# Last normalisation of a hybrid decoder layer: small tile first, part of its work on GpSimd and ScalarE

## The chip, the cores and the metric

The kernel runs on one core of one Trainium2 chip. A core has five engines that run their own instruction streams and meet at semaphores: TensorE (PE, matrix multiply; PEld is its weight load), VectorE (DVE, elementwise), ScalarE (ACT, activation functions), GpSimd (POOL, programmable cores) and SyncE (SP, which here issues the DMAs). The metric is device time in microseconds (us) of one execution.

## The reference

One inference step of one layer, for 256 prompt positions and 8 x 8 = 64 sample positions: 320 rows of width 1024. Two parallel branches (a gated linear recurrence and a gated short convolution) are merged, added to the input and normalised. Then each row goes through its 4 best of 32 experts, and a second normalisation ends the layer:

```python
def layernorm(x, g, b):
    mu = jnp.mean(x, axis=-1, keepdims=True)
    var = jnp.mean(jnp.square(x - mu), axis=-1, keepdims=True)
    return (x - mu) * lax.rsqrt(var + LN_EPS) * g + b

x = layernorm(DEEPNORM_ALPHA * x + mixed, ln1_g, ln1_b)
x = layernorm(DEEPNORM_ALPHA * x + moe_ffn(x, ...), ln2_g, ln2_b)
```

Each expert is a pair of products of 1024 x 2048 and 1024 x 1024 in float32, with a clamped SwiGLU between them. All 32 experts are used, so all their weights (about 400 MB) are read once.

## The kernel before

**Tiles.** The 320 rows are three tiles of rows on partitions, `TILES`: tile 0 and tile 1 of 128 prompt rows, tile 2 of 64 sample rows. `y_acc` (the memory of `x_tok`) holds the running sum of each tile in float32, `x1` the normalised input of the experts; in the last stage `x1` takes the output.

**Stages.** First the input projection in 56 pieces with the branches beside it, then the output projection and the first normalisation, the routing, and a long stretch of experts: each expert gathers up to 64 rows, multiplies them by weights that SyncE streams into a ring of ten slots in a fixed order, and spreads the result back over the three tiles; VectorE adds it to `y_acc` with the row's gate. The last two experts are written out by hand, after the loop.

**The order of work at the end** is written by hand in each engine's block and held together by semaphores.

- ScalarE computes the Tanh and the Copy of the last expert (`th_last`), then for the two last banks the high part of the expert's output (`y_rows`).
- TensorE makes six matmuls that spread the last expert's rows over the tiles, in two halves of the columns, in the order of `LAST_SUMS`, whose entries are (tile, first PSUM bank). Before them it waits for `c_taken` of all three tiles. Each tile's second half raises `c_done`.
- VectorE adds the last expert to `y_acc`, tile by tile in the order of `LAST_SUMS`, and lets the instruction accumulate the row's sum in `total` (`sum_ok`).
- ScalarE makes `mean` (with its sign changed) out of `total` (`mean_ok`), then squares `y_acc + mean` with an accumulated row sum in `square` (`square_ok`).
- VectorE "centres" each tile: `x1 = (y_acc + mean) * ln2g`. Ahead of the third it makes `spread = square / D + EPS` for all three tiles at once, three columns wide.
- ScalarE takes the square root (`root`), behind the third Square.
- VectorE makes the reciprocal of the root and refines it with one Newton step, four operations that each wait for the one before (`Chain`), for all three tiles at once.
- VectorE "scales" each tile: `x1 = x1 * inverse + ln2b`, and raises `out_ok`.
- SyncE waits for `out_ok` tile by tile and issues the transfer of each tile to the output.

`total`, `mean`, `square`, `spread`, `root`, `inverse` and `newton` are columns of one small tensor `mv`, one value for each row and tile. `ln2g` and `ln2b` lie in slot 2 of the ring, copied over all partitions. GpSimd builds constants at the start of the kernel and has nothing after that. In the profile a call of the helper `stt`, a VectorE instruction with two tensors and one scalar, is shown with line 1035.

Of the kernel before, what the change touches and what calls it, by code (L numbers as in the profile page):

```python
# [13 lines left out]
P = 128  # L14
D = 1024
KC = D // P
SEQ, DB, DS = 256, 8, 8
NS = DB * DS
T = SEQ + NS
TILES = [(0, P), (P, P), (2 * P, NS)]  # L20
# [14 lines left out]
EPS = 1e-5  # L35
# [9 lines left out]
ALU = mybir.AluOpType  # L45
ACT = mybir.ActivationFunctionType
# [8 lines left out]

XB, TB, CB = 2, 3, (4, 6, 4)
NEXT_LAST = ((1, 6), (0, 4), (2, 2))
LAST_SUMS = ((1, 6), (0, 4), (2, 0))
T_ORDER = (2, 0, 1)
XT_BANK = {2: 5, 0: 0, 1: 2}  # L60
LG_BANK = {2: 4, 0: 5, 1: 0}
# [16 lines left out]
def hybrid_layer(nc, x_prompt, x_sample, state_h, state_conv, state_sc, w_in, b_in, conv_a_w,  # L78
# [5 lines left out]
    with ctx:  # L84
# [3 lines left out]
        def sem(name):  # L88
            return ctx.enter_context(nc.semaphore(name))
# [11 lines left out]
        def place(name, shape, offset, dt=F32):  # L101
            return nc.alloc_sbuf_tensor_at(name, shape, dt, offset=base + offset)

        def small_tile(name, shape, dt=F32):
            n = 4
            for d in shape[1:]:
                n *= d
            at[0] += -(-n // 32) * 32
            assert at[0] <= size, at[0] - size
            return place(name, shape, at[0] - -(-n // 32) * 32, dt)  # L110
# [27 lines left out]
        x1 = place("x1", [P, 3, D], X1)  # L138
# [36 lines left out]
        mv = small_tile("mv", [P, 3, 8])  # L175
        small = small_tile("small", [P, 8])
        row_no = small_tile("row_no", [P, 1])
# [18 lines left out]
        def sm(t):  # L196
            return t[:, SEQ:T].rearrange("p (b s) -> p b s", b=DB)
# [6 lines left out]
        def y_rows(a, low):  # L204

            first = ROWS * (a ^ low)
            return ys[first:first + ROWS, a, :]
# [13 lines left out]
        def route(n):  # L221
# [52 lines left out]
        out_ok, out_sem, so_out = sem("out_ok"), sem("out_sem"), sem("so_out")  # L274
        sum_ok, mean_ok, square_ok, spread2_ok, root_ok = (
            sem(n) for n in ("sum_ok", "mean_ok", "square_ok", "spread2_ok", "root_ok"))
        dve_own, dve_end = sem("dve_own"), sem("dve_end")

        block = ctx.enter_context(nc.Block())
# [4 lines left out]
        ln2g, ln2b = ring[:, 2, 0:D], ring[:, 2, D:2 * D]  # L284
        squares = ring[:, 2, 2 * D:3 * D]
        total, mean, square, spread, root, inverse, newton = (mv[:, :, k] for k in range(7))
# [20 lines left out]
        def _(sp):  # L307
# [30 lines left out]
            rows = 0  # L338
            for src, n in ((conv_a_w, 32), (conv_a_b, 8), (lru_ba, 8), (lru_bx, 8), (lru_lambda, 8), (conv_b_w, 24)):
                v = src[0] if n > 8 else src  # L340
# [14 lines left out]
            for a in range(2):  # L355
                for h in range(2):
                    rows = slice(64 * a + 32 * h, 64 * a + 32 * h + NE)
# [58 lines left out]
            sp.wait_ge(used, n_more * (2 * UNITS) + (UNITS * NE - SLOTS + 1))  # L416
            sp.dma_start(ln2g, ln2_g[0:1, :].to_broadcast([P, D])).then_inc(ln2_in, 16)
            sp.dma_start(ln2b, ln2_b[0:1, :].to_broadcast([P, D])).then_inc(ln2_in, 16)
            for q, (t, _) in enumerate(LAST_SUMS):
                t0, n = TILES[t]  # L420
                sp.wait_ge(out_ok, q + 1)
                dst = y_prompt[0, t0:t0 + n, :] if t < 2 else y_sample.rearrange("b s d -> (b s) d")
                sp.dma_start(dst, x1[0:n, t, :]).then_inc(out_sem, 16)
            sp.wait_ge(out_sem, 48)
# [2 lines left out]
        @block.gpsimd  # L427
        def _(pool):
            pool.memset(ident[:, :], 0.0).then_inc(pool_own, 1)
            pool.memset(upper[:, :], 1.0).then_inc(pool_own, 1)  # L430
            pool.memset(ones[:, :], 1.0).then_inc(const_ok, 1)
            pool.wait_ge(pool_own, 2)
            pool.affine_select(out=ident[:, :], in_=ident[:, :], compare_op=ALU.not_equal, fill=1.0,
                               base=0, pattern=[[-1, P]], channel_multiplier=1).then_inc(const_ok, 1)

            pool.affine_select(out=upper[:, :], in_=upper[:, :], compare_op=ALU.is_gt, fill=0.0,
                               base=0, pattern=[[1, P]], channel_multiplier=-1).then_inc(const_ok, 1)
            pool.memset(wab, 0.0).then_inc(zero_ok, 1)
            pool.memset(rb[:, NE:], 0.0).then_inc(pad_ok, 1)
            pool.iota(iota, pattern=[[1, ROWS]], base=1, channel_multiplier=0,  # L440
                      allow_small_or_imprecise_dtypes=True).then_inc(const_ok, 1)
            pool.iota(row_no[:, :], pattern=[[0, 1]], base=0, channel_multiplier=1,
                      allow_small_or_imprecise_dtypes=True).then_inc(const_ok, 1)


        @block.scalar
        def _(act):
# [76 lines left out]
            for q, t in enumerate(T_ORDER):  # L524
                n = TILES[t][1]
# [67 lines left out]
            take_xgT(twice + rows_in(i))  # L593
            act.wait_ge(gm_ok, twice + (i + 1))
            act.activation(th_last, gm, ACT.Tanh, scale=SW_ALPHA / 2).then_inc(th_ok, 1)
            act.wait_ge(ht_done, twice + (i + 1))
            act.activation(th_last, PS[:, TB, :], ACT.Copy, scale=0.5).then_inc(hT_ok, 1)
            for missing, bank in ((2, XB), (0, 1)):
                act.wait_ge(used, 2 * UNITS * n_more + (UNITS * NE - missing))
                for a in range(2):  # L600
                    act.activation(y_rows(a, 0), PS[64 * a:64 * a + 64, bank, :], ACT.Copy).then_inc(yhi_ok, 1)
            for q, (t, _) in enumerate(LAST_SUMS):
                n = TILES[t][1]
# [2 lines left out]
                act.wait_ge(mean_ok, q + 1)  # L606
                act.activation(squares[0:n, :], y_acc[0:n, t, :], ACT.Square, bias=mean[0:n, t:t + 1],
                               accum_out=square[0:n, t:t + 1]).then_inc(square_ok, 1)
            act.wait_ge(spread2_ok, 1)
            act.activation(root, spread, ACT.Sqrt).then_inc(root_ok, 1)  # L610
            act.wait_ge(so_out, 96)


# [1 line left out]
        def _(pe):  # L615
# [354 lines left out]

            for q, (t, bank) in enumerate(LAST_SUMS):
                pe.wait_ge(c_taken, 6 * n_more + (3 * i + q + 1))
            for a in range(2):
                pe.wait_ge(ylo_ok, 2 * n_more + (NE + a))
                for t, bank in LAST_SUMS:
                    t0, n = TILES[t]
# [6 lines left out]
        def _(dve):  # L983
            link = Chain(dve, dve_own)
# [25 lines left out]
            ez, ab, s1, q = (spt[:, k, :] for k in range(4))  # L1010
# [20 lines left out]
            def par(col, c):  # L1031
                return prm[:, ds(c + col, 1)]

            def stt(out, in0, scalar, in1, op0, op1):
                return dve.scalar_tensor_tensor(out=out, in0=in0, scalar=scalar, in1=in1, op0=op0, op1=op1)  # L1035

            def bias_low(c, a):

                if c == 1:
                    dve.wait_ge(bias_hi, 1)  # L1040
                rows = slice(64 * a + 32, 64 * a + 64)
                part = bias4[rows, c - 1, :]
                return dve.tensor_tensor(part, bias_raw[rows, (c - 1) * HALF:c * HALF], part.bitcast(F32), ALU.subtract)

            dve.wait_ge(wab_in, 64)
            for c in range(KC):
# [25 lines left out]
                for j in range(1, 4):  # L1072
                    stt(pr(xc), xa_p[:, j:j + SEQ], par(CAW + 8 * j, c), pr(xc), ALU.mult, ALU.add)
                    last = stt(sm(xc), xa_s[:, :, j:j + DS], par(CAW + 8 * j, c), sm(xc), ALU.mult, ALU.add)
# [32 lines left out]
                if 1 <= c <= 3:  # L1107
                    last = bias_low(c, 1)
# [44 lines left out]
            for q, t in enumerate(T_ORDER):  # L1153
                n = TILES[t][1]
                for h in range(2):

                    dve.wait_ge(wout_done, 1 if t == 2 else 2 * t + 2 + h)
                    cols = slice(h * HALF, (h + 1) * HALF)
# [18 lines left out]
            for a in range(2):  # L1177
                rows = slice(a * ROWS, (a + 1) * ROWS)
# [5 lines left out]
            for q, t in enumerate(T_ORDER):  # L1184
                n = TILES[t][1]
# [6 lines left out]
                last = dve.tensor_tensor(mask[:, t, :], left[:, t, 0:NE], lg[:, t, 0:NE], ALU.is_gt)  # L1192
# [28 lines left out]
            for h in range(2):  # L1221
                last = dve.tensor_copy(pos4[:, :, h, 0, :], posm[:, :, :])
# [135 lines left out]
            for q, (t, bank) in enumerate(NEXT_LAST):  # L1358
                add(t, i - 1, 6 * n_more + (3 * i + q + 1), bank).then_inc(c_taken, 1)
            low_part(twice + NE, 1, True)  # L1360
            dve.memset(mv[NS:P, 2, :], 1.0)
            for q, (t, bank) in enumerate(LAST_SUMS):
                n = TILES[t][1]
                dve.wait_ge(c_done, 6 * n_more + (3 * NE + q + 1))
                y = halves(y_acc[0:n, t, :])
                dve.scalar_tensor_tensor(out=y, in0=PS[0:n, bank:bank + 2, :], scalar=gate[0:n, t, NE - 1:NE], in1=y,
                                         op0=ALU.mult, op1=ALU.add, accum_out=total[0:n, t:t + 1]).then_inc(sum_ok, 1)
            dve.wait_ge(ln2_in, 32)
            for q, (t, _) in enumerate(LAST_SUMS):
                n = TILES[t][1]  # L1370
                if q == 2:
                    dve.wait_ge(square_ok, 3)
                    dve.tensor_scalar(spread, square, 1.0 / D, EPS, ALU.mult, ALU.add).then_inc(spread2_ok, 1)
                dve.wait_ge(mean_ok, q + 1)
                last = stt(x1[0:n, t, :], y_acc[0:n, t, :], mean[0:n, t:t + 1], ln2g[0:n, :], ALU.add, ALU.mult)
            link = Chain(dve, dve_end)
            dve.wait_ge(root_ok, 1)
            link(dve.reciprocal(inverse, root))
            link(dve.tensor_tensor(newton, inverse, inverse, ALU.mult))
            link(dve.tensor_tensor(newton, newton, spread, ALU.mult))  # L1380
            link(dve.tensor_scalar(newton, newton, -0.5, 1.5, ALU.mult, ALU.add))
            link(dve.tensor_tensor(inverse, inverse, newton, ALU.mult))
            for q, (t, _) in enumerate(LAST_SUMS):
                n = TILES[t][1]
                stt(x1[0:n, t, :], x1[0:n, t, :], inverse[0:n, t:t + 1], ln2b[0:n, :], ALU.mult, ALU.add)\
                    .then_inc(out_ok, 1)


_INS = ["x_prompt", "x_sample", "state_rglru_h", "state_rglru_conv", "state_shortconv", "w_in", "b_in", "conv_a_w",
# [22 lines left out]
```

## Time and profile before

| What | us |
|---|---|
| median of 3 runs | 1207.89 (1207.12 to 1209.24) |
| the profiled execution's own time | 1207.79 |
| its span, first to last instruction or transfer | 1206.0 |
| TensorE busy | 1152.4 |
| VectorE busy | 514.4 |
| ScalarE busy | 255.7 |
| GpSimd busy | 3.3 |

The profile gives the start of each instruction in us from the span's start, how long it took, the engine, the line of the kernel, the operation, and what it wrote and read. A bracket tells how long the engine had been idle before it and what released it. A group of several instructions in one row has the time from the first's start to the last's end.

### The profile page before, as it was taken

How to read it: one execution, taken by the hardware profiler on the slowest of the kernel's cores; microseconds unless marked ns; L12 is line 12 of the kernel's file. 1: busy time of each engine (PE TensorE's matmuls, PEld its weight loads, DVE VectorE, ACT ScalarE, POOL GpSimd, SP SyncE). 2: the span in 40 equal slices, each digit the busy share in tenths (PEclk: the TensorE clock that was granted, in tenths of full speed). 3: DMA queues.
4: the chain of work that ended last, by engine and by line, in shares of the span. 5: the costliest groups of instructions: out<-in, count | busy, mean ns of one | idle time of the engine just before them, and what ended most of it. 6: DMA issues, size and time to landing. Idle time of an engine off the chain costs nothing.

```text
span 1206.0 us, 13920 instructions
## 1 busy us (share of the span) xinstructions
PE 1152.4 (96%) x5682; PEld 556.0 (46%) x5682; DVE 514.4 (43%) x982; ACT 255.7 (21%) x398; POOL 3.3 (0%) x13
## 2 busy tenths in 40 slices
PE   8999999999999999999999989999999999999994
PEld 8999999654333333333333323333333333333331
DVE  5888888563422322233323322232222222222236
ACT  4655655311111111111111111111111111111112
POOL 1000000000000000000000000000000000000000
PEclk9999999999999999999999999999999999999998
DMA  9766844748999999999999999999999999999994
GB/s 234 227 210 195 244 131 138 300 177 332 400 429 427 427 429 427 427 427 429 426 427 429 427 427 428 428 427 426 429 427 428 428 426 429 428 426 428 427 425 165
DMA packets 93404, 443.77 MB, mean 368 GB/s; under 512 B 7848, under 2 KB 65336, under 8 KB 67998
## 3 DMA queue, kind: packets, MB, share of 16 engines
q1 hardware_dynamic: 93246, 442.67, 90.7%
q8 instruction: 45, 0.74, 0.3%
q10 hardware_dynamic: 96, 0.22, 0.0%
q14 instruction: 17, 0.14, 0.0%
HBM read 441.34 MB, written 1.53 MB: 367 GB/s over the span
## 4 chain that ended last, share of the span: by engine, by line
PE 58%; DMA 28%; DVE 7%; issue 2%; ACT 2%; SPq 2%; DVEq 0%; ACTq 0%
DMA ring<-in_w_gu 24%; PE PS L846 20%; PE PS L886 13%; PE PS L658 7%; PE PS L754 6%; DMA ring<-in_w_down 3%; PE PS L776 3%; PE PS L678 2%; DVE w_lo L992 2%; DVE tiles L1035 1%; PE PS L762 1%; PE PS L769 1%; DVE tiles L1112 1%; PE PS L926 1%; PE PS L809 1%
## 5 line engine op out<-in xcount | busy, mean ns | idle before, releaser
L846 PE MATMUL PS<-ring,mid 128*64 128x512 f32 x1920 | 423.0, 594 | 24.4 <-DMA ring<-in_w_gu 23.7
L846 PEld LDWEIGHTS PS<-ring,mid 128*64 128x64 f32 x1920 | 135.4, 137 | 305.1 <-issue 254.8
L886 PE MATMUL PS<-ring,mid 128*64 128x512 f32 x960 | 213.1, 595 | 0.0
L1301 DVE TENSOR_SCALAR PS<-PS 128x512 f32<-128x512 f32 x30 | 21.0, 700 | 358.1 <-PE PS L846 358.1
L658 PE MATMUL PS<-x_hi,w_hi 128*128 128x320 f32 x448 | 141.5, 316 | 2.6 <-DVE w_lo L992 2.0
L658 PE MATMUL PS<-x_hi,w_lo 128*128 128x320 f32 x448 | 139.1, 311 | 0.0
L658 PE MATMUL PS<-x_lo,w_hi 128*128 128x320 f32 x448 | 139.1, 310 | 0.0
L1283 DVE TENSOR_TENSOR ys<-PS,ys 64x512 fp32r<-64x512 f32 x64 | 44.1, 688 | 193.9 <-ACT ys L572 185.6
L886 PEld LDWEIGHTS PS<-ring,mid 128*64 128x64 f32 x960 | 66.1, 137 | 130.1 <-issue 130.0
L1035 DVE SCALAR_TENSOR_TENSOR x_tok<-PS,gate,x_tok 128x1024 f32<-128x1024 f32 (+1 forms) x93 | 115.1, 1275 | 20.8 <-PE PS L776 20.8
L563 ACT ACTIVATE mid<-PS 128x512 f32<-128x512 f32 x30 | 17.9, 598 | 423.8 <-DVE PS L1301 423.8
L754 PE MATMUL PS<-x,onehot 128*64 128x512 f32 (+1 forms) x396 | 98.8, 617 | 2.9 <-DVE esel L1200 2.9
L658 PEld LDWEIGHTS PS<-x_hi,w_hi 128*128 128x128 f32 x448 | 84.7, 189 | 5.6 <-DVE w_lo L992 4.7
L658 PEld LDWEIGHTS PS<-x_lo,w_hi 128*128 128x128 f32 x448 | 84.7, 189 | 0.3
L658 PEld LDWEIGHTS PS<-x_hi,w_lo 128*128 128x128 f32 x448 | 84.7, 189 | 0.0
L572 ACT ACTIVATE ys<-PS 64x512 fp32r<-64x512 f32 x60 | 35.6, 593 | 209.1 <-PE PS L886 208.4
L992 DVE TENSOR_TENSOR w_lo<-raw,w_hi 128x1024 fp32r<-128x1024 f32 x56 | 67.0, 1223 | 19.9 <-ACT w_hi L453 19.4
L776 PE MATMUL PS<-ys,onehotT 128*128 128x512 f32 (+1 forms) x186 | 64.7, 431 | 0.0
L453 ACT ACTIVATE w_hi<-raw 128x1024 fp32r<-128x1024 f32 x56 | 59.1, 1055 | 21.2 <-DMA raw<-in_w_in 21.2
L754 PEld LDWEIGHTS PS<-x,onehot 128*64 128x64 f32 (+1 forms) x396 | 22.8, 136 | 55.9 <-issue 52.1
L776 PEld LDWEIGHTS PS<-ys,onehotT 128*128 128x128 f32 (+1 forms) x186 | 25.5, 176 | 25.4 <-issue 25.2
L678 PE MATMUL PS<-ring,mixT 128*128 128x512 f32 (+1 forms) x96 | 35.3, 597 | 1.4 <-DMA ring<-in_w_out 1.4
(232 smaller groups left out, 726.3 us busy)
## 6 DMA issues: line engine op xcount, KB each, us to landing
ring<-in_w_gu SPq DMA_DIRECT2D x124, 2048.0 KB, 39.8
ring<-in_w_down SPq DMA_DIRECT2D x62, 2048.0 KB, 38.8
raw<-in_w_in SPq DMA_DIRECT2D x56, 512.0 KB, 5.5
ring<-in_w_gu SPq DMA_DIRECT2D x8, 1024.0 KB, 8.2
ring<-in_w_out SPq DMA_DIRECT2D x4, 1024.0 KB, 6.0
ring<-in_w_down SPq DMA_DIRECT2D x4, 1024.0 KB, 41.4
x_tok<-in_x_prompt SPq DMA_DIRECT2D x1, 1024.0 KB, 5.4
out<-x SPq DMA_DIRECT2D x2, 512.0 KB, 2.7
```

What stands on the lines that cost most here:

```text
L453: act.activation(w_hi[:, q % RING], raw[:, q % RING], ACT.Copy).then_inc(hi_ok, 1)
L572: act.activation(y_rows(a, 0), PS[64 * a:64 * a + 64, XB, :], ACT.Copy).then_inc(yhi_ok, 1)
L658: last = mm(PS[:, j % 6, 0:T], w[:, q % RING, k, :], x[:, k, :], start=(k == 0 and n == 0), stop=(k == KC - 1 and n == 2))
L678: last = mm(out, mixT[:, k, t0:t0 + n], slot_out[:, k // 2, k % 2, a * HALF:(a + 1) * HALF], start=(k == 0), stop=(k == KC - 1))
L754: last = mm(PS[64 * a:64 * a + 64, XB, :], onehot[0:n, t, :], x1[0:n, t, a * HALF:(a + 1) * HALF], start=(t == 0), stop=(t == 2))
L776: last = mm(PS[0:n, bank + a, :], onehotT[:, par, t0:t0 + n], ys[:, a, :], start=True, stop=True)
L846: last = mm(PS[64 * a:64 * a + 64, b, :], xgT[:, 2 * (u % 2) + j, u // 2, :], w[:, o:o + HALF], start=False, stop=(u == 3 and j == 1))
L886: last = mm(PS[64 * a:64 * a + 64, XB, :], hT[:, j, u, :], w[:, j * D + a * HALF:j * D + (a + 1) * HALF], start=(u == 0 and j == 0), stop= ...
L992: dve.tensor_tensor(w_lo[:, q % RING], raw[:, q % RING], w_hi[:, q % RING].bitcast(F32), ALU.subtract).then_inc(lo_ok, 1)
L1035: return dve.scalar_tensor_tensor(out=out, in0=in0, scalar=scalar, in1=in1, op0=op0, op1=op1)
L1283: last = dve.tensor_tensor(y_rows(a, 1), PS[64 * a:64 * a + 64, bank, :], y_rows(a, 0).bitcast(F32), ALU.subtract)
L1301: dve.tensor_scalar(gm, gm, LIMIT, None, ALU.min).then_inc(gm_ok, 1)
```

## The change

- `LAST_SUMS` begins with tile 2 now, for TensorE, VectorE and ScalarE.
- The tiles form two groups for the root, `ROOTS`: tile 2 alone, then tiles 0 and 1. `spread` and the four Newton operations are done by GpSimd, for each group; VectorE makes each group's reciprocal, placed behind the centring of tile 2 and of tile 1. ScalarE takes each group's root behind its second and third Square.
- Tile 2 is scaled by ScalarE (an Identity with a scale for each row), and GpSimd adds `ln2b` (64 rows of 1024). Tiles 1 and 0 are scaled and shifted by VectorE, in that order.
- SyncE issues the transfers in the order 1, 2, 0.
- ScalarE computes an unused square root of one column behind the Tanh of the last expert, so that the table of the root is loaded there.
- A memset that filled the unused rows of tile 2 in `mv` is gone, and six semaphores are new.

```diff
-LAST_SUMS = ((1, 6), (0, 4), (2, 0))
+LAST_SUMS = ((2, 0), (1, 6), (0, 4))
+ROOTS = ((2,), (0, 1))
@@ SyncE
-            for q, (t, _) in enumerate(LAST_SUMS):
+            for t in (1, 2, 0):
                 t0, n = TILES[t]
-                sp.wait_ge(out_ok, q + 1)
+                if t == 2:
+                    sp.wait_ge(out2_ok, 1)
+                else:
+                    sp.wait_ge(out_ok, 2 - t)
@@ GpSimd
+            step = Chain(pool, pool_end)
+            for g, group in enumerate(ROOTS):
+                n, cols = TILES[group[0]][1], slice(group[0], group[-1] + 1)
+                var, inv, new = (v[0:n, cols] for v in (spread, inverse, newton))
+                pool.wait_ge(square_ok, 1 if g == 0 else 3)
+                pool.tensor_scalar(var, square[0:n, cols], 1.0 / D, EPS, ALU.mult, ALU.add).then_inc(spread2_ok, 1)
+                pool.wait_ge(spread2_ok, g + 1)
+                pool.wait_ge(inverted_ok, g + 1)
+                step(pool.tensor_tensor(new, inv, inv, ALU.mult))
+                step(pool.tensor_tensor(new, new, var, ALU.mult))
+                step(pool.tensor_scalar(new, new, -0.5, 1.5, ALU.mult, ALU.add))
+                pool.tensor_tensor(inv, inv, new, ALU.mult).then_inc(inverse_ok, 1)
+            pool.wait_ge(scaled_ok, 1)
+            pool.tensor_tensor(x1[0:NS, 2, :], x1[0:NS, 2, :], ln2b[0:NS, :], ALU.add).then_inc(out2_ok, 1)
@@ ScalarE
             act.activation(th_last, gm, ACT.Tanh, scale=SW_ALPHA / 2).then_inc(th_ok, 1)
+            act.activation(small[:, 1:2], row_no[:, :], ACT.Sqrt)
...
                                accum_out=square[0:n, t:t + 1]).then_inc(square_ok, 1)
-            act.wait_ge(spread2_ok, 1)
-            act.activation(root, spread, ACT.Sqrt).then_inc(root_ok, 1)
+                if q > 0:
+                    group = ROOTS[q - 1]
+                    n, cols = TILES[group[0]][1], slice(group[0], group[-1] + 1)
+                    act.wait_ge(spread2_ok, q)
+                    act.activation(root[0:n, cols], spread[0:n, cols], ACT.Sqrt).then_inc(root_ok, 1)
+            act.wait_ge(centred_ok, 1)
+            act.wait_ge(inverse_ok, 1)
+            act.activation(x1[0:NS, 2, :], x1[0:NS, 2, :], ACT.Identity, scale=inverse[0:NS, 2:3]).then_inc(scaled_ok, 1)
@@ VectorE
-            dve.memset(mv[NS:P, 2, :], 1.0)
...
+            link = Chain(dve, dve_end)
             dve.wait_ge(ln2_in, 32)
             for q, (t, _) in enumerate(LAST_SUMS):
                 n = TILES[t][1]
-                if q == 2:
-                    dve.wait_ge(square_ok, 3)
-                    dve.tensor_scalar(spread, square, 1.0 / D, EPS, ALU.mult, ALU.add).then_inc(spread2_ok, 1)
                 dve.wait_ge(mean_ok, q + 1)
                 last = stt(x1[0:n, t, :], y_acc[0:n, t, :], mean[0:n, t:t + 1], ln2g[0:n, :], ALU.add, ALU.mult)
-            link = Chain(dve, dve_end)
-            dve.wait_ge(root_ok, 1)
-            link(dve.reciprocal(inverse, root))
-            link(dve.tensor_tensor(newton, inverse, inverse, ALU.mult))
-            link(dve.tensor_tensor(newton, newton, spread, ALU.mult))
-            link(dve.tensor_scalar(newton, newton, -0.5, 1.5, ALU.mult, ALU.add))
-            link(dve.tensor_tensor(inverse, inverse, newton, ALU.mult))
-            for q, (t, _) in enumerate(LAST_SUMS):
-                n = TILES[t][1]
-                stt(x1[0:n, t, :], x1[0:n, t, :], inverse[0:n, t:t + 1], ln2b[0:n, :], ALU.mult, ALU.add)\
-                    .then_inc(out_ok, 1)
+                if t == 2:
+                    last.then_inc(centred_ok, 1)
+                if q < 2:
+                    group = ROOTS[q]
+                    rows, cols = slice(0, TILES[group[0]][1]), slice(group[0], group[-1] + 1)
+                    dve.wait_ge(root_ok, q + 1)
+                    dve.reciprocal(inverse[rows, cols], root[rows, cols]).then_inc(inverted_ok, 1)
+            link(last)
+            dve.wait_ge(inverse_ok, 2)
+            for t in (1, 0):
+                stt(x1[:, t, :], x1[:, t, :], inverse[:, t:t + 1], ln2b, ALU.mult, ALU.add).then_inc(out_ok, 1)
```

## Rows read from the trace of the kernel before

**Rows 1.** The page: busy times, and DMA's busy share in 40 slices.

```profile
PE 1152.4 (96%) x5682; PEld 556.0 (46%) x5682; DVE 514.4 (43%) x982; ACT 255.7 (21%) x398; POOL 3.3 (0%) x13
...
DMA  9766844748999999999999999999999999999994
```

**Rows 2.** Timeline, TensorE, from 1188: start, duration, engine, line, operation.

```profile
1189.56 1.62 PE L977 MATMUL PS<-ys,onehotT 128*128 128x512 f32 x6 [1.50 <-DVE ys L1283]
```

**Rows 3.** Timeline, VectorE, from 1190.77 to the end.

```profile
1190.77 1.28 DVE L1366 SCALAR_TENSOR_TENSOR x_tok<-PS,gate,x_tok 128x1024 f32<-128x1024 f32 x1 [0.51 <-PE PS L977]
...
1191.97 1.28 DVE L1366 SCALAR_TENSOR_TENSOR x_tok<-PS,gate,x_tok 128x1024 f32<-128x1024 f32 x1
...
1193.18 1.27 DVE L1366 SCALAR_TENSOR_TENSOR x_tok<-PS,gate,x_tok 64x1024 f32<-64x1024 f32 x1
...
1194.38 2.47 DVE L1035 SCALAR_TENSOR_TENSOR x<-x_tok,mv,ring 128x1024 f32<-128x1024 f32 x2
1196.78 0.16 DVE L1373 TENSOR_SCALAR mv<-mv 128x3 f32<-128x3 f32 x1
1196.84 1.27 DVE L1035 SCALAR_TENSOR_TENSOR x<-x_tok,mv,ring 64x1024 f32<-64x1024 f32 x1
1198.04 0.17 DVE L1378 RECIPROCAL mv<-mv 128x3 f32<-128x3 f32 x1
...
1198.84 0.17 DVE L1382 TENSOR_TENSOR mv<-mv 128x3 f32<-128x3 f32 x1
1199.04 3.67 DVE L1035 SCALAR_TENSOR_TENSOR x<-x,mv,ring 128x1024 f32<-128x1024 f32 x3
```

**Rows 4.** Timeline, ScalarE, from 1192.33 to its last work.

```profile
1192.33 1.15 ACT L607 ACTIVATE ring<-x_tok,mv 128x1024 f32<-128x1024 f32 x1
1193.39 0.19 ACT L607 ACTIVATION_READ_ACCUMULATOR ring<-x_tok,mv 128x1 f32 x1
...
1194.75 0.19 ACT L607 ACTIVATION_READ_ACCUMULATOR ring<-x_tok,mv 128x1 f32 x1
...
1196.12 0.19 ACT L607 ACTIVATION_READ_ACCUMULATOR ring<-x_tok,mv 64x1 f32 x1
1196.33 1.28 ACT L610 ACT_TABLE_LOAD   x1
1197.62 0.21 ACT L610 ACTIVATE mv<-mv 128x3 f32<-128x3 f32 x1
```

**Rows 5.** Timeline, ScalarE, around the last expert's Tanh (L595).

```profile
1171.29 0.60 ACT L595 ACTIVATE mid<-PS 128x512 f32<-128x512 f32 x1 [14.86 <-DVE PS L1340]
1175.28 0.60 ACT L597 ACTIVATE mid<-PS 128x512 f32<-128x512 f32 x1 [3.39 <-PE PS L769]
```

**Rows 6.** Timeline, GpSimd and VectorE, 1 to 4; last, one group of VectorE.

```profile
1.60 0.29 POOL L436 TENSOR_SCALAR_AFFINE_SELECT upper<-upper 128x128 f32<-128x128 f32 x1
1.84 1.80 POOL L438 MEMSET x<- 128x2048 f32 x1
...
2.00 1.78 DVE L996 CAST upper_r<-upper 128x128 fp32r<-128x128 f32 x1 [1.04 <-POOL upper L436]
2.14 1.71 DVE L997 CAST ones_r<-ones 128x128 fp32r<-128x128 f32 x1
...
3.79 0.15 POOL L442 IOTA row_no<- 128x1 f32 x1
...
L1200 DVE CAST esel<-where 128x128 fp32r<-128x128 f32 x31 | 6.9, 221 | 0.0
```

**Rows 7.** Timeline of SyncE's queue, then the issues: KB each, us to landing.

```profile
1202.74 0.56 SPq L423 DMA_DIRECT2D out<-x  x1
...
out<-x SPq DMA_DIRECT2D x2, 512.0 KB, 2.7
...
out<-x SPq DMA_DIRECT2D x1, 256.0 KB, 2.9
```

**Rows 8.** Timeline, ScalarE, one block of the projection: Sqrt, Copy, Identity.

```profile
44.44 1.28 ACT L509 ACT_TABLE_LOAD   x1
45.73 0.47 ACT L509 ACTIVATE tiles<-tiles 128x320 f32<-128x320 f32 x1
46.10 1.04 ACT L453 ACTIVATE w_hi<-raw 128x1024 fp32r<-128x1024 f32 x1
47.05 0.46 ACT L488 ACTIVATE dsm<-PS,dsm 128x256 f32<-128x256 f32 x1
```

More of the change, by code:

```diff
@@ L276, in hybrid_layer @@
             sem(n) for n in ("sum_ok", "mean_ok", "square_ok", "spread2_ok", "root_ok"))
+        centred_ok, inverted_ok, inverse_ok, scaled_ok, out2_ok, pool_end = (
+            sem(n) for n in ("centred_ok", "inverted_ok", "inverse_ok", "scaled_ok", "out2_ok", "pool_end"))
         dve_own, dve_end = sem("dve_own"), sem("dve_end")
```

## Prediction

> **What bounds the kernel now.** I read first the page's busy times and slices: TensorE is busy for 96% of the span and the DMA engines work at 0.9 of their time in all slices but the last [rows 1]. The change touches neither; it starts behind the last weights. So I went to the timelines of the last 18 us, engine by engine. TensorE's six last matmuls begin at 1189.56 [rows 2]. From 1190.77 on VectorE works without a gap to the end [rows 3]: three sums (one starts every 1.20 us), three centrings (two of them in 2.47 us), the spread between them, the last centring to about 1198.1, a reciprocal and four Newton operations (1198.04 to 1199.01, 0.20 us each), and three scalings of 1.2 us that end at 1199.04 + 3.67 = 1202.71. ScalarE's chain is shorter: its third accumulator read ends at 1196.31, the table load lies at 1196.33 to 1197.61, the root ends at 1197.83, 0.2 us before VectorE is free for the reciprocal [rows 4]. The table load therefore costs nothing today. GpSimd is idle from 3.94 us on [rows 6]. The last transfer is issued at 1202.74 and lands 2.9 us later, at 1205.6 [rows 7]; the span ends at 1206.0 and the execution took 1207.8, against a median of 1207.89. I sum on the trace's clock and put the difference on 1207.8, which is the median within 0.1 us.
>
> **The change, part by part.**
>
> *Taken from VectorE:* four Newton operations (4 x 0.20 = 0.8), one scaling (1.2), the spread (0.06 from its start to the next start) and a memset that lay in an idle stretch (0). Added: a second reciprocal. A reciprocal that nothing chained waits for costs as the spread does, about 0.06 to 0.17. Gross saving: 2.0 us. That is all that can be won, and 2.0 us is 0.17%: below the 0.2% (2.4 us) that a measurement of this kernel can tell from no change.
>
> *Small tile first, on TensorE and VectorE:* 0. The 64-row operation takes the same 1.27 us as the 128-row one [rows 3], and all banks are waited for before the first matmul anyway, so the first sum still starts at 1190.77.
>
> *Early table load:* it comes behind the Tanh that ends at 1171.89, and ScalarE's next work begins at 1175.28 [rows 5]. A load of 1.28 and a root of 0.2 fit in 3.4 us: 0. Without this cover they would be late in front of TensorE's last experts by 1.5 us. The later Copy, Square and Identity need no load of their own if they are in the root's set: Copy and Identity ran behind the root of 45.73 us without one [rows 8]. Square isn't seen there; I take 0 and keep the other case as a rival.
>
> *ScalarE's order:* mean and Square of the small tile as now to 1193.58; of tile 1 to 1194.94; then the first root (0.2, to 1195.06), which the first reciprocal at 1195.6 does not wait for; then mean, Square and accumulator read of tile 0, which end at 1196.5 instead of 1196.3. Queued behind the second root is the small tile's scaling, a 1024-wide activation of about 1.15 [rows 4], which must also wait for GpSimd's first Newton group.
>
> *GpSimd* now has eleven jobs, and they stand in one queue: spread A, Newton A (four chained), spread B, Newton B (four chained), the small tile's shift. Spread B, which the second root, the second reciprocal and the centring of tile 0 wait for, is queued behind Newton A. That is the new wait. No row shows GpSimd doing arithmetic. For a chained operation on a few columns the bounds are 0.15 (the iota of one column) plus a hand-over, 0.18 in all, and 0.29 (the 128-column select, one tensor read and one written) plus 0.1, 0.4 in all [rows 6]. I take 0.25, between them and a little over VectorE's 0.20. For the 64x1024 shift: a memset writes 2048 columns in 1.80, so 0.9 is the floor; the select needs (0.29 - 0.10)/128 = 1.5 ns a column with one input; a second input at the memset's 0.88 ns makes 2.4 ns, so 0.1 + 1024 x 2.4 ns = 2.4 us, which I take; the ceiling is 3.3, with the second input as dear as the first and its write.
>
> *Can GpSimd and VectorE work at once?* This is the unknown that decides. The nearest row is at the start: two VectorE casts of 128x128 that take 0.22 us elsewhere took 1.78 and 1.71 us beside GpSimd's long memset, and ended at 3.78 and 3.85, 0.14 and 0.21 us behind its end at 3.64 [rows 6]. So for at least these forms the later one stands still until the other is over. The forms here are others: a centring or scaling on VectorE reads two SBUF tensors, a GpSimd job reads one or two. Bounds: side by side, or one after the other. I take the second end, since the only row with both engines busy shows it in full. The Trainium skill, "SBUF — State Buffer", section "Who interferes with whom", says that a VectorE instruction with two SBUF inputs and a GpSimd instruction that reads SBUF use one read interface, and whichever comes second waits for the other to finish. By it the sum is the one below, 1210.7; if it doesn't hold, 1206.7.
>
> **The sum, one after the other.** VectorE: centring of the small tile 1194.38 to 1195.65, reciprocal A to 1195.75, centring of tile 1 at 1195.64 to 1196.9. Newton A is released at 1195.8, when that centring already runs, so it goes 1196.95 to 1197.95; spread B to 1198.2; second root to 1198.45 (0.05 to be released, 0.2); reciprocal B to 1198.67. VectorE has stood since 1196.9. Centring of tile 0 from 1198.56 to 1199.83, again ahead of Newton B, which then runs to 1200.9. Now the shift and the scaling of tile 1 are ready together; the shift is next in GpSimd's own queue and needs no signal from another engine (the scaled tile is there: second root 1198.45 + 1.15 = 1199.6). So it runs 1200.9 to 1203.3, and the two scalings 1203.3 to 1205.8. With the scaling first, the same 4.9 us of work ends at the same time. Tile 0's transfer is issued at 1205.83 and lands after 2.7: 1208.5, against 1205.6. That is +2.9: **1210.7**, +0.24%.
>
> Its own range: nine small GpSimd operations lie on this path, so 0.18 to 0.4 each is -0.6 to +1.35, and the shift at 0.9 to 3.3 is -1.5 to +0.9. Mixed, 1208.7 to 1212.6.
>
> **The rivals.**
>
> *Side by side (not slower).* Newton A 1195.8 to 1196.8, spread B to 1197.05, root to 1197.3, reciprocal to 1197.5, centring of tile 0 at 1197.4 to 1198.7, Newton B done at 1198.6, scalings 1198.7 to 1201.2, shift 1198.6 to 1201.0. SyncE asks for tile 1, then the small tile, then tile 0, with 0.35 us for each issue: tile 0 at 1201.4. It lands after 2.7 and perhaps half of the small tile's share (256 KB), so 1204.1 to 1204.7: -0.9 to -1.5, **1206.7**. For it: no row shows a two-input VectorE instruction held by GpSimd, and a memset may hold more than a read does. It decides once the overlapped shift costs the scalings under about 0.2 us of its 2.4 and the Newton groups don't wait for the centrings.
>
> *Partly held:* the jobs slow each other but share; half-way between the two, about **1208.7**.
>
> *GpSimd alone is slow, no holding:* at 0.4 a step and 3.3 for the shift, Newton B ends 1.35 later at 1199.95 and the shift at 1203.3; tile 0 goes out behind it at 1203.65, lands 1206.7: +1.1, **1208.9**. For more than 2.4 us the steps must pass 0.5, over every row.
>
> *Square is not in the root's set:* then a load of 1.28 stands before the first Square, before each root and before the last Square. The second root comes four loads later, 5.1 less the slack: about +3.5 on top, **1213** or so. Against it: Square ran behind Tanh without a load [rows 4], as the plain functions do.
>
> **How the numbers follow.** One after the other 0.55, side by side 0.22, partly held 0.12, slow GpSimd alone 0.07, reloads 0.04. The 2.4 us bound cuts the first case at 1210.3, just below its middle: 0.33 of it slower, 0.22 within. Side by side gives 0.19 within and 0.03 faster; partly held 0.11 and 0.01 slower; slow GpSimd 0.06 and 0.01; reloads 0.04 slower. So slower 0.39, same 0.58, faster 0.03. The forecast is the first case's 1210.7, although no class of it is certain. The range takes in side by side and most of the first case: 1206.3 to 1212.6; some 0.08 lies below and 0.1 above.
>
> **What the profile after would show.** Right: VectorE idle between the centring of tile 1 and reciprocal B, waiting at the end for spread B and the root; GpSimd's first Newton operation not over before VectorE's centring of tile 1 ends; the GpSimd shift and a scaling never at full speed together (one of them 3 us or more, or a gap of 2.4 us in front of it); ScalarE without a load behind 1188. Wrong: GpSimd's Newton operations at 0.25 us steps during a centring, and a scaling of 1.27 us beside the shift. What would make the number wrong with the mechanism right is the shift's length and the step of a small GpSimd operation. Nothing before 1188 may differ.

## The result and the profile after

The changed kernel is slower: 1210.38 us median against 1207.05 (12 runs of each), ratio 1.0027 with a 95% interval of 1.0019 to 1.0035, +3.3 us. The forecast was 1210.7, +0.24%.

VectorE's timeline of the changed kernel, from the first sum (line 1393) to its last instruction; line 1063 stands for the centrings and scalings, line 1407 for the reciprocals:

```profile
1189.55 1.27 DVE L1393 SCALAR_TENSOR_TENSOR x_tok<-PS,gate,x_tok 64x1024 f32<-64x1024 f32 x1 [0.57 <-PE PS L1005]
...
1193.17 1.27 DVE L1063 SCALAR_TENSOR_TENSOR x<-x_tok,mv,ring 64x1024 f32<-64x1024 f32 x1
...
1194.37 0.15 DVE L1407 RECIPROCAL mv<-mv 64x1 f32<-64x1 f32 x1
1194.44 1.26 DVE L1063 SCALAR_TENSOR_TENSOR x<-x_tok,mv,ring 128x1024 f32<-128x1024 f32 x1
...
1197.10 0.17 DVE L1407 RECIPROCAL mv<-mv 128x2 f32<-128x2 f32 x1 [1.40 <-ACT mv L635]
1197.19 1.26 DVE L1063 SCALAR_TENSOR_TENSOR x<-x_tok,mv,ring 128x1024 f32<-128x1024 f32 x1
...
1199.44 4.46 DVE L1063 SCALAR_TENSOR_TENSOR x<-x,mv,ring 128x1024 f32<-128x1024 f32 x2 [0.99 <-POOL mv L462]
```

Two gaps that were not there in [rows 3] (1.40 and 0.99 us), and two scalings that take 4.46 us where three took 3.67. GpSimd's timeline in the same kernel says why (lines 459 to 462 are the Newton operations, 456 the spreads, and 464 is the *shift*, the addition of `ln2b` to the small tile):

```profile
1194.67 1.08 POOL L459 TENSOR_TENSOR mv<-mv 64x1 f32<-64x1 f32 x1 [2.06 <-DVE mv L1407]
...
1195.83 0.18 POOL L460 TENSOR_TENSOR mv<-mv 64x1 f32<-64x1 f32 x1
1196.10 0.18 POOL L461 TENSOR_SCALAR mv<-mv 64x1 f32<-64x1 f32 x1
1196.37 0.19 POOL L462 TENSOR_TENSOR mv<-mv 64x1 f32<-64x1 f32 x1
1196.64 0.19 POOL L456 TENSOR_SCALAR mv<-mv 128x2 f32<-128x2 f32 x1
...
1197.42 1.08 POOL L459 TENSOR_TENSOR mv<-mv 128x2 f32<-128x2 f32 x1 [0.59 <-DVE mv L1407]
...
1199.14 0.20 POOL L462 TENSOR_TENSOR mv<-mv 128x2 f32<-128x2 f32 x1
1199.29 2.33 POOL L464 TENSOR_TENSOR x<-x,ring 64x1024 f32<-64x1024 f32 x1
```

The first Newton operation of each group takes 1.08 us, its like behind it 0.18. Both long ones start while a centring runs (1194.44, 1197.19) and end 0.05 us behind it (1195.75 against 1195.70, 1198.50 against 1198.45). At 1199.29 it is the other way: the shift is first, and the scaling that is issued at 1199.44 ends at 1202.7, 1.1 us behind the shift's end at 1201.62. Below I call this a *hold*: of two instructions on the two engines, the one that comes second does its work only when the first is over. In these rows a held instruction shows as a long one, not as an idle engine.

The second loss is in the transfers. These lines show the changed kernel's three issues by SyncE, then the data rate of its last 8 us in slices of 0.2 us:

```profile
L429 SPq DMA_DIRECT2D out<-x x3: 351/448/555, 1202.7 to 1203.9; - x3
...
DMA to landing us min/median/max: 2.8/3.8/4.2
...
GB/s 0 0 0 0 0 0 0 0 0 0 0 0 0 0 102 369 430 389 410 410 410 307 246 246 287 82 205 123 164 348 389 410 471 389 287 82 0 0 0 0
```

Tile 1 moves at about 400 GB/s for some 1.4 us, then comes the small tile's 256 KB at 80 to 290 GB/s for about as long, and only then tile 0. Before, the last transfer landed 2.9 us after its issue [rows 7]; now it takes 4.2.

To compare kernels I use two numbers that don't depend on what came before the last stage: the *stretch*, from VectorE's first sum to the end of its last scaling, and the *tail*, from there to the end of the span. Before 11.94 and 3.29 (sum 15.23); after 14.35 and 4.70 (sum 19.05, +3.8). The measured time says +3.3, with an interval of 2.3 to 4.2 us.

### The profile page after: what moved, and what is told of

Same layout as the page of the kernel before. It is cut to its first block, busy times and chain, and to the rows that moved or that the text cites. A ratio compares the mean times of both kernels' runs of the same rounds, so it can differ in the third digit from the quotient of the medians.

```text
span 1208.6 us, 13932 instructions
## 1 busy us (share of the span) xinstructions
PE 1150.4 (95%) x5682; PEld 554.4 (46%) x5682; DVE 514.3 (43%) x976; ACT 256.3 (21%) x401; POOL 9.2 (1%) x24
## 4 chain that ended last, share of the span: by engine, by line
PE 57%; DMA 29%; DVE 8%; issue 2%; ACT 2%; SPq 2%; POOL 0%; DVEq 0%; POOLq 0%; ACTq 0%
DMA ring<-in_w_gu 24%; PE PS L874 20%; PE PS L914 13%; PE PS L686 6%; PE PS L782 6%; DMA ring<-in_w_down 3%; PE PS L804 3%; PE PS L706 2%; DVE w_lo L1020 2%; DVE tiles L1063 2%; PE PS L790 1%; PE PS L797 1%; DVE tiles L1140 1%; PE PS L954 1%; PE PS L837 1%
```

## The experiments

Each kernel was timed beside the kernel before. Stretch, tail and sum (in us) are from each kernel's one profile; the ratio is from 7 to 12 runs of it. An expectation in us "against before" is compared with the ratio: 0.001 is 1.2 us.

| Kernel | stretch | tail | sum | ratio to before (95%) |
|---|---|---|---|---|
| before | 11.94 | 3.29 | 15.23 | |
| changed | 14.35 | 4.70 | 19.05 | 1.0027 (1.0019 to 1.0035) |
| psum_all | 10.58 | 4.78 | 15.36 | 1.0011 (1.0002 to 1.0020) |
| psum_last | 12.38 | 4.79 | 17.17 | 1.0018 (1.0009 to 1.0027) |
| newton_dve | 13.50 | 4.72 | 18.22 | 1.0031 (1.0020 to 1.0042) |
| shift_dve | 13.58 | 3.39 | 16.97 | 1.0012 (1.0003 to 1.0021) |
| sp_order | 14.37 | 4.10 | 18.47 | 1.0027 (1.0018 to 1.0036) |
| psum_102 | 10.58 | 4.36 | 14.94 | 1.0006 (0.9997 to 1.0016) |
| psum_actq | 10.58 | 4.80 | 15.38 | 1.0010 (1.0001 to 1.0019) |
| dummy_add | 13.89 | 3.28 | 17.17 | 1.0014 (1.0004 to 1.0023) |
| dummy_set | 11.99 | 3.38 | 15.37 | 0.9998 (0.9989 to 1.0007) |
| table_only | 11.95 | 3.34 | 15.29 | 0.9996 (0.9986 to 1.0005) |
| psum_late | 10.58 | 4.32 | 14.90 | 0.9995 (0.9986 to 1.0004) |
| psum_three | 11.17 | 3.48 | 14.65 | 0.9988 (0.9979 to 0.9997) |

**psum_all**: the changed kernel's work, with no VectorE instruction of the centrings and scalings reading two SBUF tensors. The order `NEXT_LAST` changes too, so that the PSUM banks are free in time.

```diff
+        CENTRED = {2: halves(x1[0:NS, 2, :]), 1: PS[:, 6:8, :], 0: PS[:, 4:6, :]}
-NEXT_LAST = ((1, 6), (0, 4), (2, 2))
+NEXT_LAST = ((2, 2), (1, 6), (0, 4))
@@ ScalarE, ahead of the last high part
+                    act.wait_ge(ln2_in, 32)
+                    act.wait_ge(c_taken, 6 * n_more + (3 * i + 1))
+                    act.activation(PS[:, 2:4, :], halves(ln2g), ACT.Copy).then_inc(gain_ok, 1)
@@ VectorE
-                last = stt(x1[0:n, t, :], y_acc[0:n, t, :], mean[0:n, t:t + 1], ln2g[0:n, :], ALU.add, ALU.mult)
+                last = stt(CENTRED[t], halves(y_acc[0:n, t, :]), mean[0:n, t:t + 1], PS[0:n, 2:4, :], ALU.add, ALU.mult)
-                stt(x1[:, t, :], x1[:, t, :], inverse[:, t:t + 1], ln2b, ALU.mult, ALU.add).then_inc(out_ok, 1)
+                stt(halves(x1[:, t, :]), CENTRED[t], inverse[:, t:t + 1], halves(ln2b), ALU.mult, ALU.add).then_inc(out_ok, 1)
```

> The changed kernel, with no VectorE instruction of the last stage reading two SBUF tensors: ScalarE copies ln2g into two PSUM banks while it is idle, the centrings read it there, and the centred tiles 1 and 0 are kept in PSUM, so that the scalings read one PSUM and one SBUF tensor. GpSimd's work is the same. Theory (a reading GpSimd instruction and a VectorE instruction with two SBUF inputs run one after the other): the first Newton operation of each group falls from 1.08 to about 0.2 us, the two scalings from 4.46 to about 2.5 us together, so the stretch from the first last sum to VectorE's last instruction goes from 14.35 to 10.7 to 11.0 us (before: 11.94), and the time to 0.3 to 1.2 us below the kernel before. Rival A (the first operation of a group is slow on GpSimd itself, the engines share a limit on all SBUF traffic): 14.3 us, +3 us. Rival B (VectorE pays for PSUM operands instead): centrings over 1.4 us.

Its timeline, GpSimd and VectorE:

```profile
1194.33 1.26 DVE L1068 SCALAR_TENSOR_TENSOR PS<-x_tok,mv,PS 128x1024 f32<-128x1024 f32 x1
1194.56 0.19 POOL L460 TENSOR_TENSOR mv<-mv 64x1 f32<-64x1 f32 x1 [2.05 <-DVE mv L1413]
...
1196.17 1.27 DVE L1068 SCALAR_TENSOR_TENSOR PS<-x_tok,mv,PS 128x1024 f32<-128x1024 f32 x1
1196.41 0.20 POOL L460 TENSOR_TENSOR mv<-mv 128x2 f32<-128x2 f32 x1 [0.59 <-DVE mv L1413]
...
1197.39 2.34 POOL L465 TENSOR_TENSOR x<-x,ring 64x1024 f32<-64x1024 f32 x1
1197.54 2.48 DVE L1068 SCALAR_TENSOR_TENSOR x<-PS,mv,ring 128x1024 f32<-128x1024 f32 x2
```

The same first Newton operations, beside a centring as before, take 0.19 and 0.20; shift and scalings run together, 2.34 and 2.48. VectorE pays nothing for PSUM operands: its centrings take 1.26 and 1.27 us as before. The stretch is 10.58: 3.8 us less than in the changed kernel, from where one operand of VectorE lies. That settles the mechanism against "GpSimd's first operation is slow". Against a limit on all traffic stand newton_dve and dummy_add below, where operations of two and three columns, with next to no traffic, are held for 2.1 us. But the time missed its expectation: +1.3 us, where -0.3 to -1.2 was expected. The tail stayed at 4.8, and the new copy cost time of its own (psum_late).

**psum_last**: only the scalings read PSUM (`CENTRED` and the scalings as in psum_all, without the copy of ln2g).

```diff
-                last = stt(x1[0:n, t, :], y_acc[0:n, t, :], mean[0:n, t:t + 1], ln2g[0:n, :], ALU.add, ALU.mult)
+                last = stt(CENTRED[t], halves(y_acc[0:n, t, :]), mean[0:n, t:t + 1], halves(ln2g[0:n, :]), ALU.add, ALU.mult)
```

> Half of that: only the centred tiles 1 and 0 go to PSUM, so only the two scalings read a single SBUF tensor; the centrings still read two. Theory: the first Newton operations stay at 1.08 us, the scalings are 2.5 us together beside the shift of 2.3 us; stretch 12.2 to 12.6 us, time +0.3 to +1.3 against before. Rival A: scalings still 4.46 us, stretch 14.3, +3.

The rows came as expected: first Newton operations 1.08 and 1.09 us, scalings 2.48 together beside a shift of 2.34, stretch 12.38. The centrings of tiles 1 and 0 write PSUM here but still read two SBUF tensors, and they still hold Newton: the inputs decide. The time didn't come as expected: +2.2 us (1.1 to 3.3), where +0.3 to +1.3 was expected; the tail had stayed at 4.79. The run divides the hold: the shift's hold of the scalings costs the stretch 2.0 us (14.35 - 12.38), the centrings' hold of Newton 1.8 (12.38 - 10.58).

**newton_dve**: the Newton steps back on VectorE, spreads and shift on GpSimd.

```diff
@@ VectorE, behind the centring of tile 1 (g = 0) and behind all centrings (g = 1)
+                dve.wait_ge(root_ok, g + 1)
+                link(dve.reciprocal(inv, root[0:n, cols]))
+                link(dve.tensor_tensor(new, inv, inv, ALU.mult))
+                link(dve.tensor_tensor(new, new, var, ALU.mult))
+                link(dve.tensor_scalar(new, new, -0.5, 1.5, ALU.mult, ALU.add))
+                dve.tensor_tensor(inv, inv, new, ALU.mult).then_inc(inverse_ok, 1)
```

> One part of the change undone: VectorE makes the Newton steps of both groups (chained, 0.2 us each), GpSimd keeps the two spreads and the shift of the small tile. Theory: the shift can start about 1 us earlier, right behind ScalarE's scaling, and still holds whatever two-input instruction VectorE has next; stretch 12.6 to 13.2 us, time +1 to +2 against before. Rival (only GpSimd's queue of small steps costs, the shift is free): stretch 10.9 to 11.2, time below before.

```profile
1196.28 0.45 POOL L456 TENSOR_SCALAR mv<-mv 128x2 f32<-128x2 f32 x1 [2.63 <-ACT ring L623]
...
1198.78 0.16 DVE L1397 TENSOR_TENSOR mv<-mv 128x2 f32<-128x2 f32 x1
1198.80 2.34 POOL L458 TENSOR_TENSOR x<-x,ring 64x1024 f32<-64x1024 f32 x1 [2.08 <-ACT x L632]
1198.98 2.19 DVE L1398 TENSOR_TENSOR mv<-mv 128x2 f32<-128x2 f32 x1
```

A Newton operation of two columns lasts 2.19 us beside the shift and ends 0.03 us behind it: a small instruction with two SBUF inputs is held like a large one. The first line shows the hold on a GpSimd operation with one input: spread B takes 0.45 us instead of 0.19 and ends 0.07 us behind the second centring. The rival (a free shift, stretch 11) fell. The stretch, 13.50, is 0.3 over the expected band. The time missed: +3.7 us, where +1 to +2 was expected, and it is not told apart from the changed kernel's.

**shift_dve**: tile 2 scaled and shifted by VectorE as the last of three, Newton on GpSimd. ScalarE's scaling and GpSimd's shift are gone, and SyncE's order is 1, 0, 2.

```diff
-            for t in (1, 0):
-                stt(x1[:, t, :], x1[:, t, :], inverse[:, t:t + 1], ln2b, ALU.mult, ALU.add).then_inc(out_ok, 1)
+            for t in (1, 0, 2):
+                n = TILES[t][1]
+                stt(x1[0:n, t, :], x1[0:n, t, :], inverse[0:n, t:t + 1], ln2b[0:n, :], ALU.mult, ALU.add)\
+                    .then_inc(out_ok, 1)
```

> The other part undone: tile 2 is scaled and shifted by VectorE as the last of three, GpSimd keeps the spreads and the Newton steps. Theory: nothing holds the scalings, VectorE ends at 3.67 us behind the last Newton operation instead of 4.46, stretch 13.4 to 13.7 us; the transfers come 1.2 us apart again, so the last one lands about 2.9 us after its issue instead of 4.2; time +1.3 to +2 against before. Rival (the held shift is not the loss; the added VectorE scaling is): time +3.3 or more.

The stretch of 13.58 is in its band, the last transfer lands 2.9 us after its issue as expected (tail 3.39), and the time is +1.4 us (0.4 to 2.5): the rival, +3.3 or more, fell. Against the changed kernel VectorE ends 0.8 us earlier although it has one scaling more, and the tail is 1.3 us shorter.

**sp_order**: the changed kernel with the small tile's transfer first.

```diff
-            for t in (1, 2, 0):
+            for t in (2, 1, 0):
```

> The changed kernel with one edit: SyncE issues the small tile's transfer first (2, 1, 0 instead of 1, 2, 0). The shift is done 1.1 us before the first scaling, so its transfer no longer stands between the two large ones. Theory (the rest of the loss is that tile 0's 512 KB wait behind the 256 KB of 64 rows, which move at half the rate): VectorE's stretch stays 14.35 us, the time from VectorE's end to the end of the span goes from 4.7 to about 3.5 us, time +2.0 to +2.8 against before instead of +3.3. Rival (the transfers' sum of bytes decides, or the first transfer pays a start-up): the tail stays at 4.7.

A miss in size: the tail fell to 4.10, not to 3.5, and the time, +3.3 us, shows no difference from the changed kernel's. The issues started at 1201.05 of that trace, 2.25 us ahead of VectorE's end. But the low data rate of the small tile's transfer lasted about 1.7 us, and the two large ones, ready 1.2 us apart, still closed up behind it: all three landed 3.4 to 3.6 us after their issue.

**psum_102** (transfers 1, 0, 2) and **psum_actq** (tile 2's transfer from ScalarE's queue, SyncE's being 1, 0), both on psum_all:

```diff
-            for t in (1, 2, 0):
+            for t in (1, 0, 2):
```

```diff
+            act.wait_ge(out2_ok, 1)
+            act.dma_start(y_sample.rearrange("b s d -> (b s) d"), x1[0:NS, 2, :]).then_inc(out_sem, 16)
```

> The kernel without two-input VectorE instructions (PSUM copies), with the transfers in the order 1, 0, 2. Tile 2 is ready 0.3 us before tile 0 there, so its slow transfer now stands last. Theory of the queue: it starts behind tile 0's and the end stays where it was or comes at most 0.5 us earlier (tail 4.3 to 4.8 us). Rival (a small last transfer ends sooner, as in the kernel before): tail 3.3 to 3.6, time 1 us below before.

> The same kernel, with tile 2's transfer issued from ScalarE's queue as soon as the shift is done, SyncE issuing only tiles 1 and 0. Theory (order of packets in one queue is the cost): the 16 DMA engines share between the two queues, tile 0 no longer waits for all of tile 2, tail 3.6 to 4.3 us, time -0.5 to -1 against before. Rival (the engines that serve the 64 rows are the limit): 4.7 as now.

The tails are 4.36 and 4.80. The first agrees with the theory of the queue (the end 0.4 us earlier); a small transfer at the end does not help much when a large one is issued just ahead of it. In the second the rival came true: a second queue changed nothing.

**dummy_add** and **dummy_set**: the kernel before, with one GpSimd instruction that nobody waits for.

```diff
+            spare = ring[0:NS, 2, 3 * D:4 * D]
+            pool.wait_ge(root_ok, 1)
+            pool.tensor_tensor(spare, spare, ln2b[0:NS, :], ALU.add)
```

(in dummy_set `pool.memset(spare, 0.0)` instead of the last line)

> The kernel before, with one thing added: when the root is done, GpSimd adds a 64x1024 block of a spare place and ln2b into the spare place; nobody reads it. Theory: the add is held by the last centring or gets the shared access between two VectorE instructions, and then holds a Newton operation or a scaling for about 2.3 us; VectorE's stretch goes from 11.94 to 13.2 to 14.3 us. Rival A (no engine holds another): 11.94.

> The kernel before with a GpSimd memset of the same spare 64x1024 block, started when the root is done, instead of the add: it writes and reads nothing. The Trainium skill (SBUF - State Buffer, Who interferes with whom) says that a VectorE instruction with two SBUF inputs waits only for a GpSimd instruction that reads. By that: memset of about 0.9 us beside the Newton operations, all of them at 0.17, stretch 11.94. Rival (any GpSimd access holds): one Newton operation at about 0.9, stretch 12.7.

First dummy_add, then dummy_set: GpSimd, and the reciprocal and Newton operations of VectorE:

```profile
1195.77 2.41 POOL L447 TENSOR_TENSOR ring<-ring 64x1024 f32<-64x1024 f32 x1 [1191.81 <-ACT mv L614]
...
1195.91 0.17 DVE L1382 RECIPROCAL mv<-mv 128x3 f32<-128x3 f32 x1
1196.11 2.10 DVE L1383 TENSOR_TENSOR mv<-mv 128x3 f32<-128x3 f32 x1
1198.24 0.17 DVE L1384 TENSOR_TENSOR mv<-mv 128x3 f32<-128x3 f32 x1
```

```profile
1195.85 0.94 POOL L447 MEMSET ring<- 64x1024 f32 x1 [1191.89 <-ACT mv L614]
...
1196.21 0.17 DVE L1383 TENSOR_TENSOR mv<-mv 128x3 f32<-128x3 f32 x1
1196.41 0.17 DVE L1384 TENSOR_TENSOR mv<-mv 128x3 f32<-128x3 f32 x1
1196.61 0.21 DVE L1385 TENSOR_SCALAR mv<-mv 128x3 f32<-128x3 f32 x1
```

In the kernel before, one unused add makes a 0.17 us operation last 2.10 us and the kernel 1.7 us slower (0.5 to 2.8). The reciprocal, which has one input, takes its 0.17 us while the add lasts. A memset at the same place, which reads nothing, costs the Newton operations with two inputs nothing (0.17 us each). So for them it is GpSimd's reading that collides. That agrees with the Trainium skill, "SBUF — State Buffer", section "Who interferes with whom". The expectation had all Newton operations at 0.17; the one with a single input took 0.21 and ended at 1196.82, 0.03 us behind the memset's end, as the held ones end 0.03 us behind the add. That looks like a hold by the memset, as of the casts in [rows 6], but 0.04 us in one trace doesn't show it.

**psum_late**: psum_102 with the copy of ln2g moved behind ScalarE's last high part. The reason is in psum_all's timeline of ScalarE:

```profile
1185.78 1.03 ACT L625 ACTIVATE PS<-ring 128x1024 f32<-128x1024 f32 x1 [7.56 <-DMA ring<-in_ln_b]
1186.83 1.21 ACT L628 ACTIVATE ys<-PS 64x512 fp32r<-64x512 f32 x2
```

ScalarE was idle for 7.56 us, but the loads of ln2g and ln2b, last in the weights' queue, landed only at its end. TensorE's last expert matmuls were over at 1185.5, and the high part that waits for them started 1.3 us behind them, where in psum_late it starts 0.05 us behind.

> The kernel with the PSUM copies and the transfers in the order 1, 0, 2, with ScalarE's copy of ln2g moved behind its last high part. In the three PSUM kernels that copy waited for the load of ln2g and ln2b, which lands at about 1185.7, and pushed the last high part and with it the last stage 1.2 us back (from the start of the last 16 expert matmuls to the first sum 7.6 us instead of 6.4). Theory: the stretch stays 10.6 us, the 1.2 us come back, time -0.3 to -1.0 against before. Rival (the excess of about 1 us over what the last stage shows is chance): as psum_102, +0.7.

The stretch is that of psum_102, the tail 4.32, and the ratio 0.9995 instead of 1.0006: -0.6 us, in its band, though the interval still holds no change. The intervals of the two runs overlap, so the times alone don't show the gain. The traces do: from the start of the last 16 expert matmuls to the first sum it is 6.3 us, where psum_102 has 7.6.

**table_only**: the kernel before with the early square root.

> The kernel before with the early square root alone. Theory: ScalarE's root comes 1.1 us earlier, VectorE doesn't take it earlier, the stretch stays at 11.94 us, time within 0.05% apart from the spread of the runs; no load behind 1188 and none in front of Square, Copy or Identity. Rival (Square isn't in the root's set): loads in front of Squares, +1.3 us or more.

```profile
1170.94 0.60 ACT L595 ACTIVATE mid<-PS 128x512 f32<-128x512 f32 x1 [14.86 <-DVE PS L1341]
1171.56 1.28 ACT L596 ACT_TABLE_LOAD   x1
1172.85 0.20 ACT L596 ACTIVATE small<-row_no 128x1 f32<-128x1 f32 x1
1174.82 0.60 ACT L598 ACTIVATE mid<-PS 128x512 f32<-128x512 f32 x1 [1.77 <-PE PS L770]
```

The load fits, with 1.77 us to spare, no further load follows, and the stretch is 11.95, the time 0.9996: moving a load that nothing waited for brought nothing. One detail missed: the root comes 0.65 us earlier, not 1.1, because it then waits for VectorE's spread.

**psum_three**: psum_late, with the small tile also kept in PSUM and scaled by VectorE; ScalarE's scaling and GpSimd's shift are gone, GpSimd keeps the spreads and Newton, and SyncE's order is 2, 1, 0.

```diff
+            for q, t in enumerate((2, 1, 0)):
+                n = TILES[t][1]
+                dve.wait_ge(centred_ok, q + 1)
+                dve.wait_ge(inverse_ok, 1 if q == 0 else 2)
+                stt(halves(x1[0:n, t, :]), CENTRED[t], inverse[0:n, t:t + 1], halves(ln2b[0:n, :]), ALU.mult, ALU.add)\
+                    .then_inc(out_ok, 1)
```

> As psum_late, but VectorE scales and shifts all three tiles (2, 1, 0) out of PSUM, the small tile beside GpSimd's Newton steps of tiles 1 and 0; no work of ScalarE and GpSimd on whole tiles; the transfers in the same order, so that the slow one of 64 rows is gone before the last. Theory: no instruction is held (first Newton operations 0.2 us, all scalings 1.27), VectorE has no gap over 0.1 us, stretch 11.2 to 11.5 us, tail 3.0 to 3.4 us, time -0.6 to -1.2 against before. Rival (holding comes from any use of both engines): first Newton operation of the second group about 1.1 us, stretch over 12.2.

```profile
1197.31 0.15 DVE L1403 RECIPROCAL mv<-mv 128x2 f32<-128x2 f32 x1
1197.38 3.84 DVE L1059 SCALAR_TENSOR_TENSOR x<-PS,mv,ring 64x1024 f32<-64x1024 f32 x3
...
1197.61 0.20 POOL L457 TENSOR_TENSOR mv<-mv 128x2 f32<-128x2 f32 x1 [1.18 <-DVE mv L1403]
```

VectorE does three scalings in 3.84 us beside unheld Newton steps; the stretch is 11.17, the tail 3.48 (0.1 over the band). The ratio is 0.9988, with an interval of 0.9979 to 0.9997: the one version here that is ahead of the kernel before, by 1.4 us (0.4 to 2.5). The last stage shows 0.6 of it (15.23 - 14.65). Of twelve variants the interval of this one only just leaves out no change, so the gain is likely, not certain.

## Why the prediction was right

The likeliest case, "one after the other", is what happened. "Newton A" and "spread B" are those of the small tile's group and of the second group. The steps, with the trace's clock moved by 1.22 us so that the first sum falls on 1190.77:

- *Newton A held until the centring of tile 1 ends*: forecast to end at 1197.95, measured 1197.78. The whole of the first operation was put behind the hold; it ended 0.05 us behind the hold. The step of a small GpSimd operation is 0.27 us, forecast 0.25.
- *Spread B queued behind Newton A, VectorE stands*: reciprocal B forecast for 1198.67, measured 1198.49, behind a gap of 1.40 us.
- *Newton B held by the centring of tile 0*: end forecast 1200.9, measured 1200.56.
- *The shift, 2.4 us, goes ahead of the scalings*: 2.33. VectorE's end forecast 1205.8, measured 1205.12: the held scaling ended 1.1 us behind the shift instead of 1.27, the rest is from the two Newton groups.
- *Small tile first, memset, table load, Square in the root's set: 0*: the trace after has no load behind 1188, table_only has a ratio of 0.9996, and the first sum comes 6.3 us behind the start of the last 16 expert matmuls, before the change 6.4.
- *The transfer lands after 2.7 us*: this term was wrong, it took 4.2. I had taken each transfer as alone, and left out that both scalings follow the shift at once, so that SyncE issues tile 1, tile 2 and tile 0 within 1.2 us, and that 64 rows occupy the queue as long as 128. Side by side was given "perhaps half of the small tile's share"; the likeliest case got none of it.

So a stretch of 15.0 was forecast and 14.35 measured, a tail of 3.1 and 4.70: two errors, -0.7 and +1.6, that partly cancel. The traces' sum is +3.8 against the forecast +2.9, the measured time +3.3. So the mechanism was right, but that the number came within 0.3 us is in part luck.

The chances were worse than the number. "Slower" had 0.39 and "same" 0.58; the measured +3.3 us is over the 2.4 us line, though the interval starts at 2.3. The range, 1206.3 to 1212.6, was wide enough to hold the kernel before as well. One reading of [rows 1] was wrong and bore on nothing: the DMA engines' busy share is 0.9 only from the eleventh slice on, and 0.4 to 0.9 ahead of it.

The rivals: side by side is excluded by the 1.08, 2.10 and 2.19 us rows, partly held too, since each held instruction ended within 0.05 us behind the other or a whole work time behind it. Slow GpSimd (0.4 a step) is excluded by 0.27, reloads by table_only. What side by side would have brought is psum_all's stretch: 10.58, and the prediction had 10.4 for it (1201.2 - 1190.77). Its tail would not have been the forecast one: psum_all's is 4.78.

## What to carry to other kernels

Before moving elementwise work to GpSimd, list the VectorE instructions beside it. In these runs one with two SBUF inputs and a GpSimd instruction that reads SBUF never worked together, and whichever came second waited: a 0.2 us operation then lasted 1.1 or 2.2 us. Keeping one of VectorE's operands in a free PSUM bank cost VectorE nothing and removed the collision, but the copy that puts it there has its own wait to be placed (psum_late). At the end of a kernel price the queue of the last transfers, not the last transfer alone: issued within 1.2 us, the three moved their data one after the other.

## What the runs showed of the hardware

- A transfer of 64 rows of 4 KB took about 1.4 to 1.7 us of the DMA engines (changed kernel, sp_order), at least as long as one of 128 rows (1.3 to 1.4), and issuing it from a second queue didn't change the tail (psum_actq, 4.80).
- At the start of the kernel VectorE's casts stood still beside a GpSimd memset [rows 6], while two-input operations at the end did not (dummy_set). Which instructions collide depends on the form of both. So the row at the start warned rightly that the engines can hold each other, but it showed another pair than the one that cost time here.
- The load of ln2b, last in the queue behind the weights, landed about 32 us after its issue: 1153.7 to 1185.7 in psum_all. A wait for such a load, placed in an engine's idle time, can still delay what is queued behind it, there by 1.3 us.
